# Modulation chunks spread over the first sequence's input projection, and two x tiles loaded ahead

## What was changed

Only the first sequence is touched, and nothing of what is computed.

- POOL no longer issues chunks 4 to 8 ahead of the loop. Instead it issues chunks 4 to 11 at the end of iterations 1, 3, 5, ... 15.
- PE and DVE take chunks 4 to 11 at the end of iterations 3, 5, ... 17, one per two tiles.
- SP stores chunk 4 in iteration 4, chunk 5 in iteration 6, and so on, each with the next bias row; chunk 11 is stored after the loop.
- SP issues x tiles 0 and 1 ahead of the stores of chunks 0 to 3; before, they stood behind `load_mod`. For that SP waits earlier for the end of the setup, whose buffers the x tiles overwrite.
- `expand` on POOL also waits until all twelve chunks are stored.

```
# PE and DVE
-                    if b == 0 and 5 <= it < 13:
-                        ada(it - 1)
+                    if b == 0 and it % 2 == 1 and 3 <= it <= NT + 1:
+                        ada((it + 5) // 2)
# POOL, ahead of the loop
-            for c in range(4, 9):
-                load_ada(c)
# POOL, expand
                 q.wait_ge(T.v_ada, 12)
+                for s in range(2):
+                    q.wait_ge(T.d_mods[s], 96)
# POOL, in the loop
-                    if b == 0 and 8 <= it < 11:
-                        load_ada(it + 1)
+                    if b == 0 and it % 2 == 1 and it < NT:
+                        load_ada(it // 2 + 4)
# SP
             e.dma_start(out=gqk_s[:, :], in_=gq_bc[:]).then_inc(T.d_gqk, 16)
+            setup_over(q)
+            load_x(0)
+            load_x(1)
             for c in range(4):
                 store_mod(c)
                 bias(c + 2)
...
                     load_mod(0, 0)
-                    load_x(0)
-                    load_x(1)
...
-                    if b == 0 and 6 <= it < 14:
-                        store_mod(it - 2)
-                        if it < 12:
-                            bias(it)
+                    if b == 0 and it % 2 == 0 and 4 <= it:
+                        store_mod(it // 2 + 2)
+                        if it // 2 + 4 < 12:
+                            bias(it // 2 + 4)
+                if b == 0:
+                    store_mod(11)
```

## The computation

```
mod = silu(c) @ w_ada + b_ada                  # (B, 6 * 1024)
shift_m, scale_m, gate_m, shift_f, scale_f, gate_f = split(mod, 6)
h = rms_norm(x, g_mix) * (1 + scale_m) + shift_m
proj = h @ w_in                                # 1024 -> 2560: a, g, q, k, v
y_conv = conv_module(a, g)                     # width 31, LayerNorm, swish
y_att = dilated_attention(q, k, v)             # 8 heads, three patterns
x = x + gate_m * (concat(y_conv, y_att) @ w_out)
h = rms_norm(x, g_ffn) * (1 + scale_f) + shift_f
x = x + gate_f * ((silu(h @ w_gate) * (h @ w_up)) @ w_down)
```

## The kernel as it stood

| | |
|---|---|
| time, median of 3 runs | 3559.16 us (3556.95 to 3583.53) |
| the profiled execution | 3559.84 us |
| its span on the slowest core (core 3) | 3558.7 us |
| spans of the eight cores | 3518.4 to 3558.7 us |
| PE busy | 3261.8 us, 92% |
| DVE, ACT, POOL busy | 34%, 35%, 32% |
| granted clock of TensorE, mean of core 3 | 0.967 |
| POOL's DMA queue | 21616 packets, 45.09 MB |
| SP's DMA queue | 257600 packets, 299.47 MB |

### Its profile

One profiled execution on the slowest core, in us unless ns is written; L12 is line 12 of the kernel. 1 busy time (PEld: TensorE's weight loads), 2 busy tenths in 40 slices (PEclk: granted clock), 3 DMA queues, 4 the chain that ended last, 5 costly groups with the idle time before them and its releaser, 6 DMA issues.

```text
span 3558.7 us, 70370 instructions; the slowest of 8 cores (3518.4 to 3558.7 us)
## 1 busy us (share of the span) xinstructions
PE 3261.8 (92%) x26848; PEld 2198.6 (62%) x26848; DVE 1204.8 (34%) x2000; ACT 1243.1 (35%) x2130; POOL 1156.1 (32%) x884
## 2 busy tenths in 40 slices
PE   2898789897898789897999999999999999999998
PEld 1346534474446544464677777777777777777776
DVE  1343564336543564336222222222222222222221
ACT  1336544474446544474222222222222222222221
POOL 2565267405670167405122121212222121212121
PEclk7899899998999999998999999999999999999999
DMA  9656465546555475658411121111121111211111
GB/s 172 119 115 135 115 213 123 109 106 196 159 109 124 110 227 117 166 110 266 152 54 47 44 66 43 54 36 54 37 75 39 54 54 37 72 37 54 37 54 30
DMA packets 279546, 349.06 MB, mean 98 GB/s; under 512 B 178688, under 2 KB 220672, under 8 KB 277296
## 3 DMA queue, kind: packets, MB, share of 16 engines
q1 hardware_dynamic: 257600, 299.47, 30.5%
q0 software_dynamic: 21616, 45.09, 7.7%
HBM read 271.80 MB, written 112.56 MB: 108 GB/s over the span
## 4 chain that ended last, share of the span: by engine, by line
PE 73%; DMA 10%; issue 4%; POOL 4%; DVE 4%; ACT 3%; SPq 2%; DVEq 0%; ACTq 0%; POOLq 0%
PE pp L306 72%; DMA s_xt<-x 6%; POOL s_small L1016 1%; DMA sum_s<-s_o_sb 1%; DMA s_wa<-w_ada 1%; DMA s_small<-sum_s 1%; ACT s_sqq L591 1%; SPq L1205 1%; POOL s_zt L1075 1%; DVE s_small L775 1%; SPq L297 1%; POOL s_zt L1077 0%; DVE pp L872 0%; DVE s_qkb L799 0%; DVE s_o_sb L827 0%
## 5 line engine op out<-in xcount | busy, mean ns | idle before, releaser
L306 PE MATMUL pp<-s_h2T,s_wg 128*128 128x256 bf16 x5632 | 732.4, 273 | 3.9 <-DMA s_h2T<-s_hbB 3.9
L306 PE MATMUL pp<-s_h2T,s_wu 128*128 128x256 bf16 x5632 | 731.6, 273 | 0.0
L306 PE MATMUL pp<-s_wd,s_actT 128*128 128x512 bf16 x2816 | 722.4, 379 | 2.0 <-DVE s_actT L959 2.0
L959 DVE TENSOR_TENSOR s_actT<-pp,s_sgB 128x256 bf16<-128x256 f32 x704 | 295.9, 424 | 1259.9 <-ACT s_sgB L719 1213.8
L719 ACT ACTIVATE s_sgB<-pp 128x256 f32<-128x256 f32 x704 | 269.8, 383 | 1271.9 <-PE pp L306 1187.2
L306 PEld LDWEIGHTS pp<-s_h2T,s_wg 128*128 128x128 bf16 x5632 | 552.1, 98 | 218.6 <-issue 4.6
L306 PE MATMUL pp<-s_w_in_sb,s_hT 128*128 128x512 bf16 x2560 | 583.5, 385 | 64.8 <-DVE s_qkb L799 38.0
L306 PEld LDWEIGHTS pp<-s_h2T,s_wu 128*128 128x128 bf16 x5632 | 552.0, 98 | 64.8
L306 PEld LDWEIGHTS pp<-s_w_in_sb,s_hT 128*128 128x128 bf16 x2560 | 247.5, 99 | 373.8 <-issue 105.0
L306 PEld LDWEIGHTS pp<-s_wd,s_actT 128*128 128x128 bf16 x2816 | 275.5, 98 | 184.9 <-issue 2.2
L1084 POOL TENSOR_TENSOR s_hbB<-s_t1B,s_modm 128x1024 bf16<-128x1024 f32 x64 | 150.4, 2350 | 718.0 <-DVE s_t1B L887 718.0
(11 more groups left out here) (105 smaller groups left out, 2933.5 us busy)
## 6 DMA issues: line engine op xcount, KB each, us to landing
s_xt<-x SPq DMA_DIRECT2D x128, 512.0 KB, 6.3
x1s<-s_xt SPq DMA_DIRECT2D x64, 512.0 KB, 4.2
s_x1b<-x1s SPq DMA_DIRECT2D x32, 1024.0 KB, 6.3
out<-s_ot SPq DMA_DIRECT2D x64, 512.0 KB, 2.9
vscr<-s_v_sb SPq DMA_DIRECT2D x128, 192.0 KB
s_V<-vscr SPq DMA_DIRECT2D x32, 768.0 KB, 8.6
s_lz<-rs_s SPq DMA_DIRECT2D x64, 256.0 KB, 4.3
s_wa<-w_ada POOLq DMA_DIRECT2D x12, 1024.0 KB, 32.5
```

What stands on the lines that cost most here:

```text
L306: return e.matmul(o, lhsT=l, rhs=r, start=st, stop=sp, skip_group_check=True)
L959: e.tensor_tensor(out=actT[J % 5][:], in0=pp[:, 4 + J % 4, 256:512], in1=sgB[J % 2][:], op=ALU.mult).then_inc(T.v_act, 1)
```

## Forecast, written ahead of the run

PE, busy 92% of the span, bounds the kernel; in the first 285 us it loses time to late x tiles. Startup gains, pairs and later beats put T15 9.2 us earlier: 3559.84 less that, forecast 3551 us, range 3535 to 3567.

## On the chip

Run time stayed within half a per cent, down by 0.42%.

The changed kernel takes 3549.6 us (median of 20 runs; lowest 3543.3) against 3563.8 us of the kernel before in runs made beside them (lowest 3553.8). The ratio is 0.9958, 95% interval 0.9943 to 0.9974: 9 to 20 us faster, 15 in the middle.

A forecast was written before the change was run, and what follows sets the result against it.

The forecast's parts named there:

- x0 and x1 cost the modulation 3 us: Startup: x tiles 0 and 1, issued first, delay chunks 1 to 3 and modm by 3 us, bounds 0 and 7.5.
- First scaling 2.4 us earlier, T1 at 88.5: Startup: scaling starts when modm lands at 65.2, not 67.78; T1, start of tile 1's 40 matmuls, gains 2.4 us.
- Tile 0 ends with the last w_in chunk: PE's tile 0 needs that chunk, landing at 85.3 as before, so it ends at 87.4 whatever its start.
- T2 4.9 and T3 12 us earlier: Starts of tiles 2 and 3: without chunks 4 to 8 in flight, x4 and x5 land sooner; T2 103.4, T3 near 115.
- The two parts add up: Early x tiles plus spread chunks: T1's 2.4 us gain moves x4's issue to 84.9 and carries into T2 and T15.
- A pair costs 24.2 us: Two tiles with one chunk, T2 to T10: 24.2 us each against 22.2 undisturbed, priced from T7 to T9.
- T10 to T12 costs 27.7 us with wob: Tiles 10 and 11: one wob part follows the chunk, so the pair takes 27.7 us, as T9 to T11 did.
- T15 9.2 us earlier: Start of tile 15's 40 matmuls on PE, core 3: from 271.8 to 262.6 us.
- Rival 1: Every pair, T2 to T12, takes 29.4 us as chunks stretch x tiles; T15 283.4, time 3571 us; chance 0.2.
- Rival 2: Lone chunk lands before the next x tile's issue; pairs of 22.2 us, T15 247.5, time 3535.5 us; chance 0.15.
- Rival 3: Gain does not reach the end: another core is slowest or other cores' chunks interfere; 3557 to 3562 us; chance 0.17.
- What follows T15 is no longer than 3287 us: Rest of the kernel after tile 15's start; longer than 3287 us was named as a sign of a wrong forecast.

The follow-up runs named there:

- the best kernel: Changed kernel with chunks 4 to 9 halved and started one tile later, 10 and 11 whole, wob parts late; 0.9935 of the kernel before, T15 242.6 us.

## Looking back

### Why the prediction held, point by point

The time of 3549.6 us lies 1.4 us from the forecast of 3551, but the change against the kernel before is 15 us where 9.2 were forecast, and the two agree in absolute terms partly because the kernel before was measured 4.6 us higher than the three runs shown. That closeness is luck. The interval of 9 to 20 us just reaches the forecast change; T15 accounts for 11.6 us of it, and for the rest no stage is known: it is inside the interval. The direction and the mechanism of the gain held; these are the steps, with means over the cores in place of core 3.

- *x0 and x1 cost the modulation 3 us.* 2.4 us without the spread, 3.5 to 4.1 with it. It lay well inside the bounds of 0 and 7.5. By the round robin that the Trainium skill, DMA: Bandwidth & Descriptors (Queues, rings and completion order), describes, the price would have been 7.5 us if every turn carried as much; the trace has about half or less. A chunk reads 2 MB in its 7.5 us and the two x tiles read 1 MB; counted by bytes read they would cost 3.75 us, an estimate from these numbers that lies closer than 7.5, though no run separates the two ways of counting.
- *First scaling 2.4 us earlier, T1 at 88.5.* T1 moved by 2.2 (89.2 to 87.0). Held in size, but not as the work of the early x tiles alone: these alone give 2.3, the spread alone 1.5 to 2.1, and both together 2.2.
- *Tile 0 ends with the last w_in chunk.* Shown by the wait of 2.71 us inside tile 0; that chunk came at 83.8 instead of 84.7.
- *T2 4.9 and T3 12 us earlier.* 5.6 and 11.8. Held (chunk 4 went out at 76 and not at 80, and landed at 92.4, as forecast); this is where the gain is, and the kernel with the spread alone has it whole.
- *The two parts add up.* Missed, and hidden by the sum. The forecast carried T1's 2.4 us through to T2 and T15. In the kernel with the early x tiles alone they do arrive there (T15 263.0 against 265.4), but with the spread they don't (253.9 against 251.9 without them). The prediction had argued for w_in that its last chunk lands when the bytes ahead of it are through, however early tile 0 starts; x4 shares the engines with chunk 4 in the same way, and its landing did not move with its issue. Taking chunk 4 out of x4's way moved that landing by 5.4 us, and the early x tiles are then worth about 1 us, if anything.
- *A pair costs 24.2 us.* Mis-sized: 23.1 to 23.5. The path was right: an x tile goes out some 9 us behind the even tile, lands, and the next even tile starts 8.3 us behind that (the forecast has 8.0 and 8.1 from rows 1, which give 8.2 and 8.3). The landing was priced at 7.1 us; x8, x10 and x12 took 5.3 to 6.3 as means. The price was read from one pair of one core, T7 to T9 of core 3, the slowest core, which is by selection a crowded one. The other cores were in the same trace: there T7 to T9 took 22.9 us on six of them, two beats with a chunk each and no wait, and 23.6 on core 6. Four pairs at 0.9 too much are 3.6 us.
- *T10 to T12 costs 27.7 us with wob.* 24.9 as a mean; 26.3 to 26.8 on four of the cores and 23.0 to 23.9 on the others. The cause, wob beside a whole chunk, is shown by moving wob away (23.5) and by halving the chunks (22.7). About 2.8 us too much for the mean, 1 for the slowest core.
- *T15 9.2 us earlier.* 11.6. The terms behind T2 were too large by 7.3 us in all (3.7 for the four pairs, 2.8 for T10 to T12, 0.8 behind T12), and T2 gained 0.7 more than forecast. By these terms the gain should have been 8 us above the forecast, and it was 2.4 above: the forecast counts from core 3 of the kernel before, which took 163.5 us from T2 to T15 where the mean core took 157.9. The crowded core's price and the crowded core's starting point are both too high, and most of the error cancels; that is luck too.
- *Rival 1, stretched x tiles make it slower.* It did not come about, and the kernel with a wob part at every chunk shows how far it was: even so the pairs stay at 25, below the 27.1 that it needs, and the kernel is faster than before (0.9980).
- *Rival 2, a lone chunk is gone before x is issued.* It fell for the whole chunk, which took 8.2 to 11.2 us to land over the cores of the changed kernel (chunks 5 to 11) with the next x tile issued 7 to 10 us behind it, so that only the quickest were gone in time; it came true for half a chunk (5.3 to 8.3 us). By the fit in the Trainium skill, DMA: Bandwidth & Descriptors (Anatomy of one DMA), a half takes 3.2 us, an estimate (2.0 plus 0.5 MB at 436 GB/s); the trace of the best kernel has 5.5 on core 5, the middle case.
- *Rival 3, the end is set elsewhere.* In part: the slowest core changed from core 3 to core 7, but the latest T15 moved by about as much as the mean, and the gain reached the end.
- *What follows T15 is no longer than 3287 us.* The forecast named more than that as a sign of being wrong, and on the slowest core it came: 3291.7 us behind T15 on core 7 (3548.1 - 256.4), 4.7 over the sign. As a mean over the cores that part took 4.4 us more than before. In the second execution of the same kernel it did not come: 3284.7 on the slowest core, and 3.2 us less than before as a mean. So it moved by 7.6 us between two executions of one kernel, half of the 15 us gained, and looks like scatter of the stages behind T15; that the change costs something there, no run shows.

### What to carry to other kernels

Bytes that nobody needs yet, queued behind the ones that somebody does, cost through a second queue: the small loads of the steady loop are slowed though they stand on a queue of their own. Issue such loads in pieces small enough to land before the loop's next urgent transfer, and look for the other bulk traffic that falls into the same slots (here wob, worth 2.3 us at T15 beside whole chunks and nothing beside halves). Price a contended step, and the state it starts from, by the mean over all cores rather than by the slowest one, and before adding the gains of two early starts, ask whether both end at the same transfer.

### What was not expected of the hardware

The early x tiles slow the modulation by 2.4 us when chunks 4 to 8 are queued behind w_in and by 3.5 to 4.1 when they are not; why an emptier queue makes them dearer is open. In one execution two cores had a granted clock of 0.78 over the whole input projection (60 to 300 us; 0.81 from 85 to 260 us, where other cores had 0.98 to 1.00), with matmuls 1.2 times as long (10.66 us for 40 instead of 8.79); that execution alone showed it, and its cause is open.
